# 48 KB runs for the expert weights, and a first stage that streams turned x together with the first projection weights

### What does this kernel compute?

```python
def _mixer(h, w_in, sink, lb, hgrn_g, w_up_attn, w_up_hgrn, w_out):
    proj = h @ w_in                                   # [256,1024] @ [1024,5376]
    qa, ka, va, qb, zf, zb, ib, ogb, ga, gb = jnp.split(proj, points, axis=-1)
    ...
    merged = (jax.nn.sigmoid(ga) * (y_attn @ w_up_attn)
              + jax.nn.sigmoid(gb) * (y_hgrn @ w_up_hgrn))
    return merged @ w_out

def _hier_moe(xf, w_rg, b_rg, w_re, b_re, w_gate, w_up, w_down):
    ...                                               # top group, then 2 of its 8 experts
    def block_fn(args):
        e, idx = args
        hb = x_pad[idx]
        return (jax.nn.silu(hb @ w_gate[e]) * (hb @ w_up[e])) @ w_down[e]
    ...

def reference(x, attn_norm_g, w_in, ...):
    for l in range(2):
        h = _rmsnorm(x, attn_norm_g[l])
        x = x + _mixer(h, w_in[l], ...)
        h = _rmsnorm(x, ffn_norm_g[l])
        x = x + _hier_moe(h.reshape(B * L, D), ...).reshape(B, L, D)
    return _rmsnorm(x, final_norm_g)
```

### Which lines change?

- The expert weights lie in memory as rows of 48 KB per partition: down of expert e, gate of e+1, up of e+1. From expert 7 on one transfer of 6 MB brings such a row. In the loop, two sets of three ring slots take turns, and a set is refilled when gate and up of the expert in it are through.
- x comes from the host turned, beside the first 256 columns of w_in, in four pieces of 512 KB; TensorE no longer turns it in layer 0. Rows of x still come, for the norm, from ScalarE's queue.
- w_in is packed so that a slot's load is one run of 16 KB per partition (2 KB runs before), the router weights come in one load, and all small parameters in one array `pack`, already in columns.
- TensorE's warm-up multiplies a zeroed tile, three times 512 columns, where it was eight times 128 columns of the identity.

```diff
+def chain_set(e, a):
+    if e < CHAIN_E + 3:
+        return (a, 1 - a, 2)[e - CHAIN_E]
+    return a if e % 2 == 0 else 1 - a
...
-            sp.dma_start(const[:, 0:P], t["consts"][:, 0:P]).then_inc(s_ident, 16)
-            sp.dma_start(x[:, :, 0:512], ...[:, :, 0:512]).then_inc(s_x[0], 16)
+            for i in range(4):
+                sp.dma_start(ahead[:, 1024 * i:1024 * i + 1024], t["first"][:, 1024 * i:1024 * i + 1024]).then_inc(s_first[i], 16)
...
                     if l == 0 and i == 0:
-                        sp.dma_start(dst[:, :, 0:256], src[:, :, 0:256]).then_inc(s_first, 16)
-                        sp.dma_start(dst[:, :, 256:n], src[:, :, 256:n]).then_inc(landed[slot_of(l, i)], 16)
+                        sp.dma_start(slot(0)[:, 0:2048], t["second"]).then_inc(landed[0], 16)
+                        sp.dma_start(const[:, 0:3 * P], t["consts"][:, 0:3 * P]).then_inc(s_ident, 16)
                         continue
+                    load(l, i, slot(slot_of(l, i))[:, 0:KC * n], w_in[l, i, :, 0:KC * n])
...
-                for e, k, used in ((6, 2, 1), (5, 0, 2), (4, 2, 2), (6, 0, 3), (5, 2, 3), (7, 0, 4), (8, 0, 5), (7, 2, 5),
-                                   (9, 0, 6), (8, 2, 7), (9, 2, 6)):
-                    if k == 0:
-                        pair_in(e, place(l, e, 0), used)
-                    else:
-                        part_in(e, k, place(l, e, k), ("down_mm", used))
+                def chain_in(e, s, event, used):
+                    wait(sp, event, l, used)
+                    d, src = chain_load(l, e, s)
+                    sp.dma_start(d, src).then_inc(landed[s], 16)
+                for e in range(DEPTH_E + 1, CHAIN_E):
+                    part_in(e, 2, place(l, e, 2), ("down_mm", e - DEPTH_E))
+                    pair_in(e + 1, place(l, e + 1, 0), e - DEPTH_E + 1)
+                for e, event, used in ((7, "down_mm", 5), (8, "down_mm", 6), (9, "down_mm", 7), (10, "gu_mm", 9), (11, "gu_mm", 10)):
+                    chain_in(e, place(l, e, 2), event, used)
...
                     for b in range(2):
-                        pair_in(i * 2 + (LOOP_E + b), place(l, LOOP_E + b, 0), i * 2 + (LOOP_E + b - 1))
-                        part_in(i * 2 + (LOOP_E + b), 2, place(l, LOOP_E + b, 2), ("down_mm", i * 2 + (LOOP_E + b - 1)))
+                        chain_in(i * 2 + (LOOP_E + b), place(l, LOOP_E + b, 2), "gu_mm", i * 2 + (LOOP_E + b))
...
-            pe.wait_ge(s_ident, 2 * 16)
-            pe.transpose(OB[1][:, 0:KC * DEPTH], rows[0:KC * DEPTH, :], ident[0:KC * DEPTH, 0:KC * DEPTH]).then_inc(s_lbt, 1)
-            warm_up(8)
+            pe.wait_ge(s_lb, 1)
+            warm_up(3)
             for l in range(DEPTH):
-                turn_raw(l)
+                if l > 0:
+                    turn_raw(l)
                 unit(l, 0)
...
+            def first_unit():
+                for c in range(KC):
+                    if c % 2 == 0:
+                        wait(pe, *(("raw_in", 0, c // 2 + 1) if c < 6 else ("raw_last", 0, 1)))
+                    for a in range(2):
+                        m = pe.matmul(UB[0][:, 256 * a:256 * a + 256], rawT[:, c, P * a:P * a + P], stage[:, c, 256:512],
+                                      start=(c == 0 and a == 0), stop=(c == KC - 1), skip_group_check=True)
+                inc(m, "unit_mm")
...
+                for q in range(3):
+                    if l == 0:
+                        act.wait_ge(s_first[q], 16)
...
+                        src = stage[:, c, 0:256] if l == 0 else EB[q][:, 256 * j:256 * j + 256]
+                        m = A(rawT[:, c, :], src, ACT.Copy, scale=attn_g[:, l, c:c + 1])
+                    inc(m, "raw_in")
+                    if l == 0 and q == 1:
+                        act.dma_start(x[:, :, :], t["x"].rearrange("b (t p) d -> p (b t) d", p=P)).then_inc(s_x, 16)
```

More of the change, by code:

```diff
@@ L60 @@
 MIXED = ((0, 0, 4), (0, 4, 8), (1, 0, 4), (1, 4, 6), (1, 6, 8))
-LOOP_E = 10
+LOOP_E = 12
+CHAIN_E = 7
 AHEAD, WIDE, SPLIT = 9, 10, 11
@@ L75 @@
 MIXER_AT = CONST["win0"][0]
+PACK_W = 24 + 3 * KC * DEPTH + DEPTH * HEADS + DEPTH * (GROUPS + NE)
 def slot_of(l, n):
@@ L92, in place @@
         return (AHEAD, WIDE, SPLIT)[k]
[L93 to L99, removed]
+    if k == 2:
+        if e < CHAIN_E:
+            return (3 * a + 2, 3 * b + 2, 8)[e - DEPTH_E - 1]
+        return 3 * chain_set(e, a)
+    if e <= CHAIN_E:
+        return (3 * a, 3 * b, 6, AHEAD)[e - DEPTH_E - 1] + k
+    return 3 * chain_set(e - 1, a) + 1 + k
+def chain_set(e, a):
+    if e < CHAIN_E + 3:
+        return (a, 1 - a, 2)[e - CHAIN_E]
+    return a if e % 2 == 0 else 1 - a
 def mixer_loads(l, s):
@@ L107, in pieces @@
 def pieces(e, k):
-    if e > DEPTH_E + 1 and k == 1:
-        return 0
-    return 2 if e == DEPTH_E + 1 and k < 2 else 5 if (e, k) == (DEPTH_E, 2) else 1
+    if k == 2:
+        return 5 if e == DEPTH_E else 1
+    if e <= DEPTH_E:
+        return 1
+    if e == DEPTH_E + 1:
+        return 2
+    return 1 if k == 0 and (e <= CHAIN_E or e == NE - 1) else 0
 def expert_loads_on(l, s, e_end):
@@ L176, in layers_program @@
         hT = wide[:, NT * D:SLOT_W].rearrange("p (c s) -> p c s", c=KC)
-        gate = sb("gate", [P, 16, S])
         qT = sb("qT", [P, NT, 4, P])
-        late = sb("late", [P, 2 * SLOT_W])
-        late0, late1 = late[:, 0:SLOT_W], late[:, SLOT_W:]
+        late = sb("late", [P, 3 * SLOT_W])
+        late0, late1 = late[:, 0:SLOT_W], late[:, SLOT_W:2 * SLOT_W]
+        gate = late[:, 2 * SLOT_W:].rearrange("p (c s) -> p c s", c=16)
         yaT = sb("yaT", [P, 4, S])
@@ L188, in layers_program @@
         small = sb("small", [P, 256])
-        gains = sb("gains", [P, DEPTH, KC])
-        gains2 = sb("gains2", [P, DEPTH, KC])
-        cols = sb("cols", [P, 24 + 2 * KC * DEPTH])
+        pack = sb("pack", [P, PACK_W])
+        cols = pack[:, 0:24 + 2 * KC * DEPTH]
+        gains2 = pack[:, 56:72].rearrange("p (l c) -> p l c", l=DEPTH)
+        sink = pack[:, 72:88].rearrange("p (l h) -> p l h", l=DEPTH)
+        bias = pack[:, 88:PACK_W].rearrange("p (l n) -> p l n", l=DEPTH)
         lbs = sb("lbs", [P, 2, DEPTH, 8])
-        sink = sb("sink", [P, DEPTH, HEADS])
         tail = sb("tail", [P, 512])
         wr = tail[:, 0:KC * (GROUPS + NE)].rearrange("p (c n) -> p c n", c=KC)
-        bias = sb("bias", [P, DEPTH, GROUPS + NE])
         ctl = sb("ctl", [1, 1 + MAX_OVER], I32)
@@ L207, in layers_program @@
         vv = late1[:, n_b + 1536:n_b + 1792].rearrange("p (t s) -> p t s", t=NT)
-        rows = late1[0:104, SLOT_W - P:SLOT_W]
+        stage = ahead.rearrange("p (c n) -> p c n", c=KC)
         am4 = late1[:, n_b + 1024:n_b + 1536].rearrange("p (m s) -> p m s", m=4)
@@ L330, in layers_program @@
         s_const, s_wr, s_fin, s_out = (sem(n) for n in ("const_in", "router_in", "final_in", "out_done"))
-        s_x = [sem(f"x_in{half}") for half in range(2)]
-        s_head, s_ident, s_rows, s_first = (sem(n) for n in ("head_in", "ident_and_gain_rows_in", "rows_landed", "landed_first"))
+        s_first = [sem(f"first_in{i}") for i in range(4)]
+        s_head, s_ident, s_x = (sem(n) for n in ("head_in", "ident_in", "x_in"))
         PEV = {}
@@ L380, in expert_load, with run_of, chain_load @@
             if k < 2:
-                return slot3(s, KC, FE), t["w_expert_pair"][l, e, :, k, :].rearrange("p (c f) -> p c f", c=KC)
+                return slot3(s, KC, FE), t["w_expert"][l, e, :, 1 + k, :].rearrange("p (c f) -> p c f", c=KC)
             return slot(s).rearrange("p (h n) -> p h n", h=2), \
-                t["w_expert_down"][l, e, :, :].rearrange("(p h j) d -> p h (j d)", h=2, p=P)
+                t["w_expert"][l, e + 1, :, 0, :].rearrange("p (h n) -> p h n", h=2)
+        def run_of(s, n):
+            if s < RING:
+                return ring[:, s:s + n, :].rearrange("p s n -> p (s n)")
+            return late[:, (s - RING) * SLOT_W:(s - RING + n) * SLOT_W] if s < AHEAD else deep[:, 0:n * SLOT_W]
         def pair_load(l, e, s):
-            both = late[:, :] if s == RING else deep[:, :] if s == AHEAD else \
-                ring[:, s:s + 2, :].rearrange("p s n -> p (s n)")
-            return both, t["w_expert_pair"][l, e, :, :, :].rearrange("p k n -> p (k n)")
+            return run_of(s, 2), t["w_expert"][l, e, :, 1:3, :].rearrange("p k n -> p (k n)")
+        def chain_load(l, e, s):
+            return run_of(s, 3), t["w_expert"][l, e + 1, :, :, :].rearrange("p k n -> p (k n)")
         def spread(ap):
@@ L439, in router_in @@
                     wait(sp, "down_mm", l - 1, DEPTH_E + 1)
[L440 to L445, removed]
+                sp.dma_start(tail[:, 0:KC * (GROUPS + NE)], t["w_router"][l]).then_inc(s_wr, 16)
             def load(l, n, dst, src):
@@ L454, in _ @@
                     n = min(512, IN_W - 512 * i)
-                    dst, src = slot3(slot_of(l, i), KC, n), w_in[l].rearrange("(c p) n -> p c n", p=P)
                     if l == 0 and i == 0:
```

(105 more changed lines are left out.)

16 lines of the change are left out of this document (5 added, 11 removed).

### What does the profiler show before the change?

The page is one execution under the profiler, slowest core; times in us unless marked ns, Lnnn a source line. Parts: engine busy times, 40 slices in busy tenths (PEclk is TensorE's granted clock), DMA queues, the critical chain, the costliest instruction groups (busy, mean ns, idle before and its releaser), DMA issues.

```text
span 1369.2 us, 27017 instructions
## 1 busy us (share of the span) xinstructions
PE 1176.0 (86%) x11438; PEld 737.4 (54%) x11438; DVE 512.2 (37%) x1161; ACT 350.9 (26%) x1000; POOL 4.0 (0%) x10
## 2 busy tenths in 40 slices
PE   9999999899967777777899999998998767767785
PEld 8888886544433333333487888864444333333342
DVE  3554442535423322322345534334353322322323
ACT  2437640122211111111124467201121111111112
POOL 0000000000000000000000000000000000000000
PEclk9999999999999989989999999999999998998997
DMA  9923365899999999999994233659999999999995
GB/s 336 329 100 124 123 271 213 324 427 430 429 428 433 427 432 431 427 433 428 411 383 139 93 129 126 282 215 410 428 426 429 432 428 433 429 430 433 428 429 219
DMA packets 63134, 468.23 MB, mean 342 GB/s; under 512 B 14489, under 2 KB 18769, under 8 KB 44882
## 3 DMA queue, kind: packets, MB, share of 16 engines
q1 hardware_dynamic: 62466, 466.06, 82.8%
q10 hardware_dynamic: 592, 1.06, 0.2%
HBM read 466.06 MB, written 1.05 MB: 341 GB/s over the span
## 4 chain that ended last, share of the span: by engine, by line
PE 53%; DMA 36%; DVE 6%; ACT 2%; issue 2%; SPq 0%; ACTq 0%; DVEq 0%
DMA ring<-in_w_expert_pair 20%; DMA late<-in_w_expert_pair 16%; PE score L860 14%; PE unit L644 13%; PE unit L641 7%; PE turn L885 3%; DVE yaT L1897 3%; PE unit L796 2%; PE score L724 1%; PE score L780 1%; PE unit L767 1%; PE turn L767 1%; PE out L780 1%; PE out L796 1%; PE turn L876 1%
## 5 line engine op out<-in xcount | busy, mean ns | idle before, releaser
L644 PE MATMUL unit<-deep,ring 128*128 128x256 f32 x896 | 199.0, 380 | 0.0
L1896 DVE TENSOR_SCALAR yaT<-yaT 64x256 f32<-64x256 f32 x64 | 18.3, 285 | 482.6 <-ACT qT L1365 482.6
L860 PE MATMUL score<-ring,qT 128*32 128x256 f32 x2176 | 148.1, 427 | 48.3 <-DMA ring<-in_w_expert_pair 47.1
L644 PEld LDWEIGHTS unit<-deep,ring 128*128 128x128 f32 x896 | 168.2, 190 | 24.8 <-issue 3.0
L860 PE MATMUL score<-late,qT 128*32 128x256 f32 x1664 | 118.2, 442 | 64.6 <-DMA late<-in_w_expert_pair 63.3
L860 PEld LDWEIGHTS score<-ring,qT 128*32 128x32 f32 x2176 | 75.7, 119 | 117.9 <-DMA ring<-in_w_expert_pair 56.7
L844 PE MATMUL score<-x,ft 128*32 128x256 f32 x1024 | 130.1, 636 | 5.5 <-issue 5.5
L860 PEld LDWEIGHTS score<-late,qT 128*32 128x32 f32 x1664 | 59.1, 122 | 121.9 <-issue 85.3
L1364 ACT ACTIVATE yaT<-score 64x256 f32<-64x256 f32 x64 | 24.1, 377 | 380.3 <-PE score L860 380.3
L1897 DVE RECIPROCAL yaT<-yaT 64x256 f32<-64x256 f32 x64 | 111.7, 1745 | 2.2
L641 PE MATMUL unit<-ring,deep 128*128 128x256 f32 x448 | 98.8, 380 | 0.0
(11 more groups left out here) (279 smaller groups left out, 1324.6 us busy)
## 6 DMA issues: line engine op xcount, KB each, us to landing
ring<-in_w_expert_pair SPq DMA_DIRECT2D x28, 4096.0 KB, 23.7
late<-in_w_expert_pair SPq DMA_DIRECT2D x24, 4096.0 KB, 23.4
ring<-in_w_expert_down SPq DMA_DIRECT2D x34, 2048.0 KB, 20.9
gate<-in_w_expert_down SPq DMA_DIRECT2D x26, 2048.0 KB, 21.8
ring<-in_w_in SPq DMA_DIRECT2D x19, 2048.0 KB, 15.8
ring<-in_w_expert_pair SPq DMA_DIRECT2D x8, 2048.0 KB, 7.3
deep<-in_w_expert_pair SPq DMA_DIRECT2D x4, 2048.0 KB, 15.4
ring<-in_w_out SPq DMA_DIRECT2D x4, 2048.0 KB, 8.3
```

The lines of the kernel that those rows point to most:

```text
L644: m = pe.matmul(b[:, 256 * a:256 * a + 256], w[:, c, c0 + P * a:c0 + P * a + P], h[:, c, :], start=(c == 0), stop=(c == KC - 1))
L860: m = pe.matmul(part(HB, b)[32 * q:32 * q + 32, :], hs[:, b, c % 2, c // 2, :], (wg, wu)[q // 2][:, c, :].rearrange("p (m j) -> p m j", j= ...
```

### How fast was the old version?

| what | value |
|---|---|
| median of 3 executions | 1369.3 us |
| profiled execution, its own time | 1371.02 us |
| its span in the trace | 1369.2 us |
| TensorE matmul busy | 1176.0 us (86%) |
| VectorE, ScalarE busy | 512.2 us, 350.9 us |
| bytes moved, packets | 468.23 MB, 63134 |
| DMA share of slices 1 to 2 and of 9 to 20 of 40 | 90% or more |
| rate in slices 10 to 19, in 28 to 39 | 411 to 433 GB/s, 426 to 433 GB/s |
| chain that ended last | PE 53%, DMA 36%, DVE 6% |

### Faster or slower?

Change in run time: +0.49%.

The changed kernel took 1375.26 us (median of 9 executions, 1372.24 to 1376.61), the kernel before 1367.76 us in the same comparison. The ratio is 1.0049 with a 95% interval of 1.0036 to 1.0062: slower by half a per cent, some 6.7 us. The profiled execution took 1375.26 us, its span is 1373.3 us. Where this text compares single points of two traces, it has to be kept in mind that the trace of the kernel before is of an execution of 1371.02 us, 3.3 us above its median: the two spans differ by 4.1 us, the medians by more.

What follows compares the result with a forecast made beforehand. The prediction took TensorE to bound the beginning and the DMA engines the experts. From 1369.3 us it took 3 us for the beginning and 3 us for the expert loads, about 1363.3 us, range 1354 to 1370.5.

Steps and rivals of the forecast that it cites:

- 3 us from the beginning: Start of the kernel: the 2.90 us of transposes go and the first projection unit starts 3 us earlier.
- 3 from the rate of the expert loads: Expert loads: longer DMA runs save 5.7 us at most over 46 loads; half was counted, 3 us.
- The first unit: Start of the kernel: the first projection unit starts near 6.8 us, 3 us earlier, with its pieces there when wanted.
- the first piece: Start of the kernel: the first 512 KB of turned x is there and scaled by about 4 us.
- the warm-up: TensorE at the start: 1536 columns where 1024 took 3.71 us, so 5.6 us from about 1.2 us on.
- These 3 us: Mixer: bound by TensorE, whose progress frees the expert weight slots, so the 3 us gained at the beginning reach the end.
- One run of 48 KB per partition in place of two: Expert loads: an estimated 15 ns per packet, so 0.8% or 0.12 us saved per 6 MB; 3 us counted.
- The queue of loads: Expert loads: stays full; a set is refilled some 6 us after landing, while the other has 8 us of transfer left.
- The way to a slower kernel: Expert loads: engines finish unevenly and idle, 0.25 us on each of 46 loads, 11.5 us, making 1378 us; slower had chance 0.11.

Runs made afterwards that it cites:

- the three other kernels with 48 KB runs: The changed kernel with only each layer's last 6 MB load split (1373.48 us), with x requested early (1370.58 us), or without the overflow code (1372.9 us).

### Why was the prediction wrong?

Forecast were 1363.3 us, 0.44% faster, with 3 us from the beginning and 3 from the rate of the expert loads. Measured were 1375.26 us, 0.49% slower.

The main cause is two new waits that cost more than the change gained. First, the rows of x, which the norm needs, land at 19.8 us; asked for behind the first four pieces instead, the fourth projection unit starts 5.6 us earlier and the ratio to the kernel before falls from 1.0049 to 1.0018. Second, down of expert e and gate/up of e+1 share one semaphore; with each 6 MB load in two parts, each with its own, the experts of layer 1 take 408.7 us in place of 411.9 and the ratio is 1.0027. With both undone it is 0.9985: 8.8 us less, more than the whole loss.

Point by point:

- The first unit was to start near 6.8 us, 3 us earlier. It started at 6.45 us, 3.3 earlier, and its pieces came in time. The number is right in part by luck: the first piece was to be scaled by about 4 us and was at 6.40, as ScalarE waited until 5.49 us (by the profile for the small parameters in `pack`), and the warm-up took 4.89 us in place of 5.6.
- These 3 us were to reach the end, as TensorE binds the mixer. This is the first step that failed. The sum followed the turned x, the warm-up and the first unit, and left out the other input of the same stage. In the kernel before, x as rows came early, since TensorE turned it from there, and its norm was done by 14 us. In the changed kernel ScalarE asks for it at 6.62 us, while SyncE's queue already holds 2 MB loads. It cost an idle 3.36 us and about 2 us of lower clock, so the experts began 2.8 us later, not 3 earlier.
- One run of 48 KB per partition in place of two was to save 3 us over 46 expert loads. In layer 0 that is right in kind and size: landings of the loop came every 14.54 us (381.6 to 614.2 us for 16 experts) where they had come every 14.60 (423.6 to 628.0 for 14). Over 46 loads that would be 2.8 us. In layer 1 of this execution they came every 14.61 us, no faster than before, with one of 15.7 among them; in the three other kernels with 48 KB runs it was 14.54 to 14.58 there.
- The queue of loads was to stay full. It did: the DMA share is 1.00 or more in every window from 280 to 640 us. The way to a slower kernel that the prediction named, DMA engines idling between 6 MB transfers, did not happen.
- What that left out is the second failed step: a full queue says when the last byte comes, not how much work stands behind it. The estimate took a landing of 6 MB as equal to one of 4 MB and one of 2 MB. Before, in layer 1, down of 29 started 5.8 us ahead of gate/up of 30, which started on its landing. In the changed kernel, gate/up of 30 begins 5.6 us behind its landing (1341.53 against 1335.96) and gate/up of 31 14.7 us behind it, where 9.7 us lay between the two before. In the loop, that work hides under the next load. Behind the last landings of a layer nothing hides it.
- What the two waits don't explain: the experts of layer 0 take some 2 us more than before in every changed kernel. With the loads in two parts, TensorE loses them there behind expert 28, 1.6 us in gate and up of 28 (5.45 us against 3.84) and 1.6 in a longer stop at a branch (5.80 against 4.19). Why that stop is longer stays open. It is one reason why the kernel with both waits undone gains only 0.15% and not the 0.44% of the forecast.

### What carries over to other kernels?

When loads are merged, ask what the first consumer of the merged piece had been doing while the second half was still under way: in the steady loop it costs nothing, behind the last two loads it is paid in full, so merge in the loop and keep the tail apart. When a stage is made to start earlier, list every input of it and of the stage behind it, with the place of each in the queues; the one that used to be early for another reason (x was needed to be turned) is the one that is forgotten.

### What did the runs show of the hardware?

**A load on a second queue.** The 1 MB of x, asked for by ScalarE at 6.62 us, took 13.22 us to land, 79 GB/s, while SyncE's loads kept the DMA engines full. In the first part ScalarE's queue moved nothing: none of its packets in the windows from 6 to 10 us, beside 345 of SyncE's; x has its first 25 packets of 4 KB in the window from 10 to 11. Then the two took turns. From 14 to 16 us, 43 packets of ScalarE's queue stand beside 42 of SyncE's, which carry 16 KB each, so x gets a fifth of the bytes. Why the first packets came more than 3 us after the request, no run shows. The Trainium skill, "DMA: Bandwidth & Descriptors", section "Queues, rings and completion order", says that an engine goes round its queues packet by packet, a packet there being several descriptors; the counts of 43 and 42 agree with taking turns and don't show how much goes at each turn. In SyncE's queue, right behind the 2 MB of first pieces, the same x was there by 11.74 us.

**Instructions come by DMA too.** The gaps of 4.19, 5.80 and 7.42 us at the branch behind the loop of layer 0 (in the kernel before, with the loads in two parts, and in the changed kernel) each ended 2.3 to 3.5 us after a 16 KB packet of an instruction queue had begun (in the windows from 634, 638 and 640 us, each 1 us long). In both kernels in which the branch was left out, the gap was gone. The Trainium skill, "Runtime: NRT & Kernel Launch", section "Instruction fetch mechanics", says that a taken branch to a page not held makes the engine wait for its fetch; the trace agrees. In the changed kernel the gap cost next to nothing, as the load behind it was awaited at the same time: gate and up of 29 started at 650.70 us with it and at 650.45 without.

**Where the wait stands decides what runs slowly.** With 6 MB under one semaphore, TensorE waits for weights in front of down; before, and with the loads in two parts, in front of gate and up. Down of expert 29 of layer 1 took 2.90 us and that of expert 28 in layer 0, without the branch, 3.64 us, each right behind such a wait, against 1.93 us for the downs of 30 and 31, which follow none; in the loop four downs behind waits of 1.5 us took 1.93 us as well. Before, gate/up of 31 took 5.45 us behind its wait, against 3.83. TensorE's granted clock from 500 to 600 us went with it:

```profile
500.00:600.00 100.00, 73.22 (x902) 34.46 (x898) 29.86 (x63) 15.28 (x42) 0.00 (x0) 0.91 1.00 430
```

That is the changed kernel with its loads in two parts: 0.91 as before the change, where the 6 MB loads had 0.86.
